# Hybrid trunk: the third mixer starts under the gate's projection units and lives in other buffers

### What does this kernel compute?

```python
h = rms_norm(x, norm1)
proj = jnp.einsum('btd,de->bte', h, w_in)
aq, ak, av, iq, ik, iw, bq, bk, bv, cz, cxbc, cdt = jnp.split(proj, SPLIT_OFFSETS, axis=-1)
# A: indexer, top-k, softmax attention   B: band attention   C: below
xbc_c = silu(causal_dwconv(cxbc, ...));  xs, bs, cs = split(xbc_c)
y, h_last = ssd_scan(xs, dt, a, bs, cs, h0, block)
y = (y + d_skip[:, None] * xs).reshape(b, t, C_WIDTH)
g = (y * silu(cz)).reshape(b, t, C_GROUPS, C_WIDTH // C_GROUPS)
g = g * rsqrt(mean(g * g, axis=-1) + EPS)          # then * gate_norm
x = x + concat[o_a, o_b, o_c] @ w_out
x = x + square(relu(rms_norm(x, norm2) @ w_up)) @ w_down
```

### Which lines change?

The units of z become the last two of the input projection (13 and 14) and those of xbc units 9 to 12. Mixer C begins at slot 107 instead of 123, and a token tile takes six slots instead of five. The gate's product with y is no longer made in each group: y is kept in place in XC and multiplied at slot 126, and the gate's sums (127), roots (128) and norms (129 to 132) are steps with slots of their own. As X is now in use while mixer C runs, its buffers move to the halves of U and MIX that the operands of mixers A and B do not need; some are shared (MM with EX, CTS with EB, the state's rows with TB and EX). The load of the old state waits for the operand split of mixers A and B instead of the end of the projection.

```diff
-        ("z", COL_Z, 0), ("z", COL_Z + UNIT, 1),
         ("xbc", COL_XBC, 0), ("xbc", COL_XBC + UNIT, 1), ("xbc", COL_XBC + 2 * UNIT, 2),
-        ("xbc", COL_XBC + 3 * UNIT, 3)]
+        ("xbc", COL_XBC + 3 * UNIT, 3), ("z", COL_Z, 0), ("z", COL_Z + UNIT, 1)]
...
-    at = SLOTS_PROJ + 3
+    at = CHUNKS * Q_Z + 3
     due["last"] = due["cb"] = at
     for t in range(3):
-        due["tile", t] = at + 5 * t
+        due["tile", t] = at + 6 * t
         for g in range(C_GROUPS):
-            due["y", t, g] = at + 5 * t + g + (t < 1)
-        due["so", t] = at + 5 * t + 5
-    due["gate"] = at + 17
+            due["y", t, g] = at + 6 * t + (1, 2, 4, 5)[g]
+        due["so", t] = at + 6 * t + 6
+    due["gate"] = at + 19
+    due["gsum"] = due["gate"] + 1
+    due["grms"] = due["gate"] + 2
+    for g in range(C_GROUPS):
+        due["gnorm", g] = due["grms"] + 1 + g
...
-    take = carve(Xf)
+    take = carve(Uf[:, 8 * TOK:16 * TOK])
+    H0, _, EX = take([8, P]), take([2 * P]), take([2, UNIT])
+    take = carve(Uf[:, 24 * TOK:32 * TOK])
     XD, XDD, BT = take([C_WIDTH]), take([C_WIDTH]), take([UNIT])
-    EX, MM = take([2, UNIT]), take([2, UNIT])
-    EB, CTS = take([2, UNIT]), take([2, UNIT])
-    ST, H0, SO = take([C_WIDTH]), take([8, P]), take([C_WIDTH])
-    YT = take([2, P])
+    take = carve(MIX[:, 0:8, :].rearrange("p k t -> p (k t)"))
+    ST, EB = take([C_WIDTH]), take([2, UNIT])
+    SO = {1: TB[:, 0:C_WIDTH], 2: EX.rearrange("p a b -> p (a b)")}
...
                 for j in range(2):
                     mix_operand(j).then_inc(x_mix.sem, 1)
+                dve.drain().then_inc(ssd_free.sem, 1)
...
                             ins = dve.scalar_tensor_tensor(
-                                out=YT[r, p, 0:n], in0=XC[r, kb, at:at + n], scalar=dskip[r, kb:kb + 1],
+                                out=XC[r, kb, at:at + n], in0=XC[r, kb, at:at + n], scalar=dskip[r, kb:kb + 1],
...
-                    dve.tensor_tensor(Z[:, 2 * g:2 * g + 2, o:o + n], Z[:, 2 * g:2 * g + 2, o:o + n], YT[:, :, 0:n], ALU.mult)
...
+                    yield due["gate"]
+                    dve.drain()
                     for g in range(C_GROUPS):
+                        z2, y2 = Z[:, 2 * g:2 * g + 2, :], XC[:, 2 * g:2 * g + 2, :]
+                        if g % 2 == 0:
+                            dve.wait_ge(z_ready.sem, z_ready.at(l, g // 2 + 1))
+                        dve.tensor_tensor(z2[:, :, 0:SEQ], z2[:, :, 0:SEQ], y2[:, :, 0:SEQ], ALU.mult)
+                        dve.tensor_tensor(z2[:, :, SEQ:TOK], z2[:, :, SEQ:TOK], y2[:, :, CTX + SEQ:CTX + TOK], ALU.mult)
+                        dve.drain().then_inc(gz.sem, 1)
+                    for g in range(C_GROUPS):
+                        yield due["gnorm", g]
                         dve.wait_ge(grms.sem, grms.at(l, g + 1))
```

More of the change, by code:

```diff
@@ L65 @@
         ("aq", COL_AQ, 0), ("bq", COL_BQ, 0), ("bk", COL_BK, 0), ("bv", COL_BV, 0),
-        ("z", COL_Z, 0), ("z", COL_Z + UNIT, 1),
         ("xbc", COL_XBC, 0), ("xbc", COL_XBC + UNIT, 1), ("xbc", COL_XBC + 2 * UNIT, 2),
-        ("xbc", COL_XBC + 3 * UNIT, 3)]
+        ("xbc", COL_XBC + 3 * UNIT, 3), ("z", COL_Z, 0), ("z", COL_Z + UNIT, 1)]
+Q_CONV = [k for k, _, _ in PROJ].index("xbc")
+Q_Z = [k for k, _, _ in PROJ].index("z")
 Q_OUT = len(PROJ)
@@ L120, in schedule @@
         due[k] = due["b", "pv", 2] + 1 + i
-    at = SLOTS_PROJ + 3
+    at = CHUNKS * Q_Z + 3
     due["last"] = due["cb"] = at
     for t in range(3):
-        due["tile", t] = at + 5 * t
+        due["tile", t] = at + 6 * t
         for g in range(C_GROUPS):
-            due["y", t, g] = at + 5 * t + g + (t < 1)
-        due["so", t] = at + 5 * t + 5
-    due["gate"] = at + 17
+            due["y", t, g] = at + 6 * t + (1, 2, 4, 5)[g]
[5 more added lines that the diff above has]
+        due["gnorm", g] = due["grms"] + 1 + g
+    assert due["gnorm", C_GROUPS - 1] < SLOTS_AB - 1
     return due
@@ L372, in trunk @@
     cache_b_in = Count(nc, "cache_b_in", 3, step=16)
-    x_free = Count(nc, "x_region_free", 1)
+    ssd_free = Count(nc, "ssd_buffers_free", 1)
     relu_idx = Count(nc, "relu_idx", 24)
@@ L407, in trunk @@
     so_ready = Count(nc, "state_rows_ready", 2)
-    so_out = Count(nc, "state_rows_stored", 2, step=16)
-    gz = Count(nc, "gated", 1)
+    so_out = [Count(nc, f"state_rows{i}_stored", 1, step=16) for i in range(2)]
+    gz = Count(nc, "gated", 4)
     gsq = Count(nc, "gate_squares", 4)
@@ L622, in _ @@
                     store_rows(l, 6 * i + 2 * t + 1, X_ + "v", t, VTOK[:, t, :], v_out)
-            pool.wait_ge(x_free.sem, x_free.at(l, 1))
+            pool.wait_ge(ssd_free.sem, ssd_free.at(l, 1))
             apart(pool)
@@ L637, in _ @@
                 pool.dma_start(to[ds(l, 1), 0].rearrange("a (k h) p n -> (h p) (a k) n", h=2),
-                               SO.rearrange("p (k n) -> p k n", n=P)).then_inc(so_out.sem, 16)
+                               SO[i + 1].rearrange("p (k n) -> p k n", n=P)).then_inc(so_out[i].sem, 16)
             pool.wait_ge(lrow_out.sem, lrow_out.at(l, 2))
@@ L652, in _ @@
         pool.wait_ge(lrow_out.sem, lrow_out.at(DEPTH, 0))
-        pool.wait_ge(so_out.sem, so_out.at(DEPTH, 0))
+        for stored in so_out:
+            pool.wait_ge(stored.sem, stored.at(DEPTH, 0))
         pool.wait_ge(kidx_out.sem, kidx_out.at(DEPTH, 0))
@@ L957, in mixers @@
                         out = mb(key)[:, 2 * p * n:2 * (p + 1) * n]
-                        mm = pe.matmul(out, XD[0:n, f:f + P], MM[0:n, k % 2, 2 * p * n:2 * (p + 1) * n], start=True, stop=(t == 0))
+                        mm = pe.matmul(out, XD[0:n, f:f + P], EX[0:n, k % 2, 2 * p * n:2 * (p + 1) * n], start=True, stop=(t == 0))
                         if t:
-                            mm = pe.matmul(out, ST[:, f:f + P], CTS[:, k % 2, 2 * p * n:2 * (p + 1) * n], start=False, stop=True)
+                            mm = pe.matmul(out, ST[:, f:f + P], EB[:, k % 2, 2 * p * n:2 * (p + 1) * n], start=False, stop=True)
                     done_filling(mm, key)
@@ L977, in mixers @@
                         tile(t + 1)
-                yield due["gate"]
+                yield due["gsum"]
                 gate()
@@ L1209, in gate @@
                 def gate():
-                    act.wait_ge(gz.sem, gz.at(l, 1))
+                    yield due["gate"]
                     for g in range(C_GROUPS):
+                        act.wait_ge(gz.sem, gz.at(l, g + 1))
                         act.activation(SQZ[:, 2 * g:2 * g + 2, :], Z[:, 2 * g:2 * g + 2, :], ACT.Square).then_inc(gsq.sem, 1)
+                    yield due["grms"]
+                    act.wait_ge(so_out[0].sem, so_out[0].at(l, 1))
                     for g in range(C_GROUPS):
@@ L1230, in mixers @@
                         yield due["so", t]
-                        if t == 2:
-                            act.wait_ge(so_out.sem, so_out.at(l, 1))
                         for i in range(2):
@@ L1235, in mixers @@
                             filled(act, l, key)
-                            drained(act.activation(SO[:, i * UNIT:(i + 1) * UNIT], mb(key), ACT.Copy), key)
+                            drained(act.activation(SO[t][:, i * UNIT:(i + 1) * UNIT], mb(key), ACT.Copy), key)
                         act.drain().then_inc(so_ready.sem, 1)
@@ L1240, in mixers @@
                         tile(t + 1)
-                yield due["gate"]
-                gate()
+                yield from gate()
             def conv_newest_tap(half):
@@ L1274, in _ @@
             mix.take(SLOTS_AB + CHUNKS * N_OUT)
-            act.wait_ge(so_out.sem, so_out.at(l, 2))
             for stored in rows_out + [v_out]:
@@ L1450, in read_out @@
                     xr = conv_rows()
+                    if half == 0:
+                        dve.wait_ge(rows_out[0].sem, rows_out[0].at(l, 2))
+                        dve.wait_ge(rows_out[1].sem, rows_out[1].at(l, 1))
                     dve.memset(xr[:, :, 0:CTX], 0.0)
@@ L1687, in weights @@
                     k, at, n = 4 * t + g, CONV_AT[t], TILES[t][1]
-                    e_, m_ = EX[0:n, k % 2, 0:HPG * n], MM[0:n, k % 2, 0:HPG * n]
-                    eb, ct = EB[:, k % 2, 0:HPG * n], CTS[:, k % 2, 0:HPG * n]
+                    m_ = EX[0:n, k % 2, 0:HPG * n]
+                    ct = EB[:, k % 2, 0:HPG * n]
                     dve.wait_ge(ex_ready.sem, ex_ready.at(l, k + 1))
@@ L1692, in weights @@
                     filled(dve, l, key)
-                    ins = dve.tensor_tensor(m_.rearrange("p (j s) -> p j s", j=HPG), e_.rearrange("p (j s) -> p j s", j=HPG),
+                    ins = dve.tensor_tensor(m_.rearrange("p (j s) -> p j s", j=HPG), m_.rearrange("p (j s) -> p j s", j=HPG),
                                             mb(key)[0:n, 0:n].unsqueeze(1).broadcast_to([n, HPG, n]), ALU.mult)
@@ L1697, in weights @@
                     if t:
-                        dve.tensor_tensor(ct.rearrange("p (j s) -> p j s", j=HPG), eb.rearrange("p (j s) -> p j s", j=HPG),
```

(15 more changed lines are left out.)

### What did one profiled run look like?

One profiled execution on the slowest core, in us unless ns is written; L12 is line 12 of the kernel. 1 busy time (PEld: TensorE's weight loads), 2 busy tenths in 40 slices (PEclk: granted clock), 3 DMA queues, 4 the chain that ended last, 5 costly groups with the idle time before them and its releaser, 6 DMA issues.

```text
span 3180.1 us, 52626 instructions
## 1 busy us (share of the span) xinstructions
PE 3096.0 (97%) x20829; PEld 3045.7 (96%) x20829; DVE 1714.2 (54%) x2135; ACT 1146.6 (36%) x1373; POOL 136.7 (4%) x115
## 2 busy tenths in 40 slices
PE   6999999899999999999999999998999999999998
PEld 5999999799999999999999999987999999999998
DVE  4566467775434444444556745587644443443444
ACT  3334443243333333333433445433432333333333
POOL 4000000020000000000110000000100000000001
PEclk8999999899999999999999999998999999999999
DMA  5535444244444444454454444522444444544542
GB/s 179 170 112 157 137 138 127 60 135 145 150 150 147 152 147 150 148 149 151 146 147 137 149 131 126 154 87 81 145 150 149 148 152 146 151 148 149 150 147 92
DMA packets 233861, 444.41 MB, mean 140 GB/s; under 512 B 23072, under 2 KB 23520, under 8 KB 233424
## 3 DMA queue, kind: packets, MB, share of 16 engines
q1 hardware_dynamic: 228320, 426.37, 44.1%
q0 software_dynamic: 5424, 16.43, 1.6%
HBM read 430.94 MB, written 12.85 MB: 140 GB/s over the span
## 4 chain that ended last, share of the span: by engine, by line
PE 68%; issue 28%; DVE 2%; DVEq 1%; ACT 1%; POOLq 1%; DMA 0%; ACTq 0%; SPq 0%
PE G L682 21%; PE G L684 20%; PE G L683 20%; PE M L719 1%; PE M L958 1%; PE M L852 1%; PE M L906 1%; POOLq L528 1%; PE M L960 0%; DVEq L1375 0%; PE M L796 0%; PE M L777 0%; DMA U<-in_x_prompt 0%; PE M L710 0%; DVE TB L1764 0%
## 5 line engine op out<-in xcount | busy, mean ns | idle before, releaser
L1347 DVE TENSOR_TENSOR raw_parts<-raw,whi 128x1024 fp32r<-128x1024 f32 (+1 forms) x816 | 1016.5, 1261 | 855.9 <-ACT whi L1078 841.1
L1078 ACT ACTIVATE whi<-raw 128x1024 fp32r<-128x1024 f32 (+1 forms) x816 | 850.0, 1045 | 1424.1 <-PE G L684 1399.1
L682 PE MATMUL G<-X_parts,whi 128*128 128x320 f32 x3840 | 1198.1, 312 | 27.5 <-DVE raw_parts L1347 23.2
L684 PE MATMUL G<-X_parts,raw_parts 128*128 128x320 f32 x3840 | 1187.9, 309 | 0.0
L683 PE MATMUL G<-X_parts,whi 128*128 128x320 f32 x3840 | 1187.7, 309 | 0.0
L682 PE MATMUL G<-U_parts,whi 128*128 128x320 f32 x2560 | 797.8, 312 | 13.8 <-DVE U_parts L1516 13.8
L684 PE MATMUL G<-U_parts,raw_parts 128*128 128x320 f32 x2560 | 793.8, 310 | 0.0
L683 PE MATMUL G<-U_parts,whi 128*128 128x320 f32 x2560 | 793.6, 310 | 0.0
L682 PEld LDWEIGHTS G<-X_parts,whi 128*128 128x128 f32 x3840 | 722.3, 188 | 33.6 <-issue 23.7
L683 PEld LDWEIGHTS G<-X_parts,whi 128*128 128x128 f32 x3840 | 722.4, 188 | 0.4
L684 PEld LDWEIGHTS G<-X_parts,raw_parts 128*128 128x128 f32 x3840 | 722.1, 188 | 0.0
(11 more groups left out here) (269 smaller groups left out, 1335.8 us busy)
## 6 DMA issues: line engine op xcount, KB each, us to landing
raw<-in_w_up SPq DMA_DIRECT2D x256, 512.0 KB, 3.7
raw<-in_w_down SPq DMA_DIRECT2D x256, 512.0 KB, 3.6
raw<-in_w_in SPq DMA_DIRECT2D x224, 512.0 KB, 3.6
raw<-in_w_out SPq DMA_DIRECT2D x64, 512.0 KB, 3.7
U<-in_x_prompt SPq DMA_DIRECT2D x2, 1024.0 KB, 7.5
out_y_prompt<-U SPq DMA_DIRECT2D x8, 256.0 KB, 2.4
bias_ext<-XC POOLq DMA_DIRECT2D x2, 768.0 KB, 4.4
raw<-in_w_in SPq DMA_DIRECT2D x16, 80.0 KB, 2.0
```

The source lines that it names most:

```text
L682: pe.matmul(out, hi, xh, start=(i == 0 and k == 0), stop=False)
L684: mm = pe.matmul(out, lo, xh, start=False, stop=(c == part[1] - 1 and k == KC - 1))
L1078: act.activation(whi[:, c % 4, :, cols], raw[:, c, :, cols], ACT.Copy).then_inc(high_done.sem, 1)
L1347: dve.tensor_tensor(wlo[:, c, :, cols], raw[:, c, :, cols], whi[:, c % 4, :, cols].bitcast(F32), ALU.subtract)\
```

### How fast was the old version?

| | before |
|---|---|
| median of 3 runs | 3184.26 us (3183.16 to 3186.72) |
| the profiled execution's own time | 3181.89 us |
| its span | 3180.1 us |
| TensorE (PE) busy | 3096.0 us, 97% |
| VectorE (DVE) busy | 1714.2 us, 54% |
| ScalarE (ACT) busy | 1146.6 us, 36% |
| mean granted TensorE clock | 0.986 |
| line 1492, one tap of the convolution on one block | 551 ns, 96 times |

### What was expected?

TensorE was taken as the bound, busy 3096.0 of 3180.1 us. Terms 8.4 + 5 + 8 - 5.5 gave 16 to 17 us in each layer, 33 us in two: 3151 us, range 3134 to 3172.

### Faster or slower?

Faster: a run takes 1.4% less time than it did.

The change takes 45 us off: 3139.97 us (median of 4 runs, 3139.2 to 3141.93) against 3185.16 us (3183.16 to 3186.72), a ratio of 0.9861 with a 95% interval of 0.9849 to 0.9873. The profiled execution took 3141.93 us, the slowest of its four, while that of before, 3181.89 us, was faster than all four of its timed runs; the two traces therefore show 39.9 us of the difference.

What follows compares the result with a forecast made beforehand.

Steps and rivals of the forecast that it cites:

- the charge for the convolution: Second attention, now also holding the convolution: VectorE load rises to about 0.8, costing 5 to 6 us in each layer.
- the groups' waits: Third mixer's twelve groups: TensorE idles 9.6 us behind VectorE's tile and state steps; half goes, about 5 us per layer.
- the clock: Third mixer's stretch, 500 to 680 us: TensorE kept busy gets back about 8 of 10.5 us of granted clock per layer.
- The gate's tail: End of the third mixer's gate, nothing left to multiply: with earlier slots its 8.4 us of TensorE idle per layer goes.

### Why was the prediction right, and where it missed?

The forecast was 3151 us, 3134 to 3172; the time was 3139.97 us, inside and 11 us under the middle. Its main mechanism was right. Of its four terms the charge for the convolution was wrong, the one for the groups' waits rested mostly on the wrong cause, and the one for the clock was too large.

**The gate's tail: right, and the main cause.** The forecast said that the gate's tail, which ran with nothing left to multiply, would be covered and its 6.9 + 1.5 = 8.4 us of idle in each layer would go. Both waits are gone. With the gate alone made due again after the output projection's first half, the changed kernel took 3176.45 us, ratio 0.9977 (0.9965 to 0.9989) to the kernel before, against 0.9861: 37 of the 45 us. With the groups at five slots for a token tile as well, covering the tail is worth 26 us (0.9987 to 0.9905). Covering it took 22.5 us of TensorE's idle time with six slots and 23.2 us with five. Some 7 us of that the kernel before did not have: in these runs the wait for the squares was 5.1 us in each layer, against 1.5, with two weight splits and the product with z ahead of them on VectorE.

**The waits in the groups: about the right size, but mostly for another reason.** Half of 9.6 us of idle in each layer was expected to go, by slots of their own and the gate's multiply taken out. 7.3 us went (2.3 us are left), and 1.6 us came back as a weight split that is late behind the last group's norm and operand split. The waits of layer 0 by run show what did it. With all slots of mixer C put back and only the order of units, the buffers and the lighter groups left they were 8.3 us; with the early start added, at five slots for a token tile, 4.5 us; with six slots 2.3 us. So the largest part, 3.8 us, came with the early start, to which the forecast gave no part in this term. Why the groups wait less there was not separated. In time, putting back only the five slots cost 12 us (3152.17 us, ratio 0.9905), and with all slots back the kernel took 3186.91 us, ratio 1.0009 (1.0000 to 1.0019): lighter groups and order of units alone gained nothing. What lighter groups bring in the early place was not tried.

**The clock: 6 us in each layer instead of 8.** In the traces the same 20829 instructions were busy 12.0 us less over two layers. The step that missed is that a TensorE kept busy would get back about 8 of at most 10.5 us, as it had stood at 1.00 before the third mixer began. For the tail the mechanism held. After its wait for the operand the kernel before resumed at a clock of 0.50, with 0.47 us for a multiply; when 5 us of that wait were filled with multiplies that nobody reads, it resumed at 1.00, with 0.31 us. This alone gained no time, 3182.66 us, ratio 0.9999 (0.9990 to 1.0009): TensorE was 1.65 us ahead and then waited 1.36 us for the operand's next part. For the groups it did not hold throughout. In layer 0 of the changed kernel the clock falls once where TensorE has no rest over 1 us; at 0.94 over 60 us with 59.26 us busy this costs at most 0.06 x 59.26 = 3.6 us. Stretches of 5 us:

```profile
545.00:550.00 5.00, 5.00 (x24) 3.44 (x23) 2.74 (x10) 4.20 (x6) 0.00 (x0) 0.79 0.32 105
550.00:555.00 5.00, 5.00 (x20) 5.00 (x20) 2.64 (x5) 0.00 (x0) 0.00 (x0) 0.52 0.00 0
555.00:560.00 5.00, 5.00 (x31) 3.85 (x30) 2.04 (x9) 1.63 (x3) 0.00 (x0) 1.00 0.29 106
```

The columns are the stretch, its length and TensorE's busy time, then the busy time of weight loads, VectorE, ScalarE and GpSimd, the granted clock, and the load of the DMA engines. At 0.52 this is nearly all at the lower of the two levels, 1.2 GHz, with TensorE busy for 5.00 of 5.00 us. What ran before it were the group's narrow float32 multiplies, in order of time on TensorE:

```profile
541.26 0.60 PE L728 MATMUL M<-ident,XC 128*64 128x128 f32 x4 [0.74 <-DVE MIX L1725]
...
545.57 1.10 PE L915 MATMUL M<-SS,ident 16*128 16x64 f32 x8
546.60 0.48 PE L967 MATMUL M<-U 64*128 64x128 f32 x2
```

Layer 1 runs the same multiplies behind the same rest of 0.74 us, and there the clock stays at 1.00:

```profile
2077.59 0.60 PE L728 MATMUL M<-ident,XC 128*64 128x128 f32 x4 [0.74 <-DVE MIX L1725]
...
2081.90 1.10 PE L915 MATMUL M<-SS,ident 16*128 16x64 f32 x8
```

```profile
2085.00:2090.00 5.00, 5.00 (x35) 4.52 (x34) 3.67 (x8) 0.57 (x1) 0.00 (x0) 1.00 0.02 6
```

The Trainium skill says in "TensorE: Matmul & The Clock Gate", Part 1, that the half rate is the state of an idle array and that activity releases it. The bare tail agrees, with 0.50 behind a wait of 6.9 us; the stretch from 550 us doesn't, since 0.74 us is the longest rest in the 10 us ahead of its fall. What the clock goes by in such a stretch, and why it fell in one layer and not in the other, stays open.

**The charge for the convolution: wrong.** The forecast took off 5.5 us in each layer because the convolution would now fall on the second attention and load VectorE to 0.8, the load at which TensorE had rested 3.8 of 60 us elsewhere. TensorE rested 0 of the 120.00 us from 320 to 440 us, and VectorE's load was 75.17/120 = 0.63, up from 63.11/120 = 0.53. Two steps failed. The first is the sum of the load: 8 to 9 us for each unit of 31 us would be 33 us in this stretch, but 12.1 us came, as part of the convolution had been there already. The second is the price: the 3.8 us at a load of about 0.8 were TensorE's waits for the third mixer's own steps, from 500 to 560 us of the kernel before (total, times, longest, us):

```profile
PE M L719 <- DVE X L1693: 2.2, 2, 1.6
PE M L906 <- DVE X L1719: 0.8, 1, 0.8
PE M L958 <- DVE X L1725: 0.8, 1, 0.8
```

None is a wait for a weight split, which is what a VectorE loaded with the convolution could have made late in the second attention. There VectorE had slack to draw on, as the groups of its trace from 344 to 440 us show, first before and then changed (count | busy, mean ns of one | idle before):

```profile
L1347 DVE TENSOR_TENSOR raw_parts<-raw,whi 128x1024 fp32r<-128x1024 f32 x25 | 30.3, 1222 | 12.6 <-ACT whi L1078 11.6 <-issue 0.4
L1492 DVE SCALAR_TENSOR_TENSOR XC<-TB,prm,XC 128x323 f32<-128x323 f32 x12 | 5.8, 549 | 0.1
```

```profile
L1355 DVE TENSOR_TENSOR raw_parts<-raw,whi 128x1024 fp32r<-128x1024 f32 x24 | 29.2, 1222 | 5.7 <-ACT whi L1087 4.5
L1503 DVE SCALAR_TENSOR_TENSOR XC<-TB,prm,XC 128x323 f32<-128x323 f32 x36 | 17.6, 551 | 1.9 <-ACT XC L1259 1.8
```

Taps went from 12 to 36, 11.8 us more, and the idle time before the weight splits halved; no split came late.

**The sum.** Forecast 16 to 17 us in each layer (its terms add up to 15.9). The traces show 8.4 + 7.3 - 1.6 = 14.1 us of idle and 6.0 us of clock, 20.1 us, and 40 us in two layers; the medians differ by 5 us more, as the two profiled executions lie on the near sides of their runs. The charge that did not come makes 11 us in two layers, as much as the forecast missed by. That this one term matches the whole miss is luck: the other errors (0.7 us more idle gone and 2 us less clock in each layer, 2.6 us too much in all) work against those 5 us.

### What carries over to other kernels?

A chain of small steps that closes a stage costs its full idle time if the bound engine has nothing else to do, and little if it is given slots ahead of the last independent work: here 37 of 45 us hang on that one placement. Reordering the units and finding the buffers another home only make the slots free; alone they gained nothing. When work is moved under a stretch, compute that stretch's new load from what enters less what was there already or leaves, and take the price of that load from the waits that this stretch can have: here the price was borrowed from 3.8 us of waits of another kind, and none came. Time given back ahead of a wait is not yet gained: with the bare tail filled, 1.65 us of clock ended in a wait of 1.36 us for the next operand.

### What did the runs show of the hardware that was not expected?

In layer 0 of the changed kernel the granted clock fell to 0.52 over 5 us in which TensorE was busy throughout, after a group of narrow float32 multiplies. The same multiplies in layer 1 left it at 1.00, so they are not enough for the fall. The kernel before shows such a fall too, under its second attention in layer 0: 0.88 and 0.78 in the two stretches of 5 us from 395 us, with TensorE busy for all 10 us.

With the gate's tail bare and the groups early, ten runs of one program fell into two clusters, near 3171 us at a mean clock of 0.987 to 0.988 and near 3180 us at 0.984 to 0.985; why one execution goes one way is open. With the tail covered the four runs of the changed kernel lay within 2.8 us, those at five slots within 6.7 us, too few to say that a covered tail also makes the time steadier.
